# The high part of the gate weights: from ScalarE's cast to GpSimd's multiplication by ones

## The chip, the cores and the metric

The kernel runs on one core of a Trainium2 chip. The metric is the time of the whole program on the device in microseconds, the median of several runs. A profile records one execution of it.

## What is computed

One layer of a transformer-like trunk, 512 latent tokens and 256 context tokens, width 2048, all in float32: an adaLN modulation, one input projection that feeds four token mixers (neighbourhood attention, a bidirectional Mamba-2 scan, grouped-query attention, a Fourier mixing), their merge, and an expert-choice mixture of 16 experts. The change lies in the merge:

```python
def merge(branches, gates_raw, w_branch, w_out):
    g = jax.nn.sigmoid(gates_raw).reshape(..., N_BRANCH, D_MODEL)
    y = g[..., 0, :] * (branches[0] @ w_branch[0])
    for i in range(1, N_BRANCH):
        y = y + g[..., i, :] * (branches[i] @ w_branch[i])
    return y @ w_out
```

`gates_raw` is the last part of the projection `h @ w_in`: 4 branches of 2048 columns each, of a weight with 2048 rows.

## The kernel before

The gate stage makes, for 16 column tiles of 128 and 4 branches, 64 **blocks**. Its loop `Fori(0, KT // 2)` runs 8 times over 8 blocks (`b` from 0 to 7), each engine with its own copy of the loop; semaphores tie them together. All pairs of buffers are taken in turn, by `k = b % 2`.

A float32 product is made of three faster ones in the type `float32r`. A weight w is rounded to a high part, the rest w - high is the low part, and `products` (L702 to L704) issues three matmuls: high by high, high weight by low input, low weight by high input. So each weight tile needs two passes of an elementwise engine: one that writes the high part, one that subtracts it.

Per block n, in the order in which each engine meets it:

- **SP** (the queue of loads): L421 loads `w_raw`, 1 MB of the gate's weights, two blocks at a time; it waits for `gw_lo` of the block two before, the last reader of the buffer. Then for each of the two blocks L426 (`b_ada_row`), L427 (`w_branch_sb`), and L429, which loads `w_ada_sb`, 1 MB of adaLN weights. `w_ada_sb` has one buffer only, so L429 waits until the block before has read it (`ada_tap`). SP takes its instructions strictly in order.
- **ScalarE**: L1080 casts `w_branch_sb` to its high part; L1083 takes the sigmoid of the gate product; L1086 casts `w_raw` of block **n + 2** to `w_hi`; L1089 copies a row to `ada_stage`, which L1091 sends out.
- **GpSimd** (POOL): L1688, `w_lo` = `w_raw` - `w_hi`, which counts `gw_lo` up.
- **VectorE** (DVE): L1407, the low part of `w_branch_sb`; then 16 instructions, L1413 and 15 times L1416, that sum `w_ada_sb` times the vector SiLU(c) into `ada_acc`, each waiting for the one before; then L1420, gate times branch, once the branch product is finished, and L1424 or L1427, the sum over branches.
- **TensorE**: 48 matmuls of the gate product (waits for `gw_lo`; counts `gate_ps`), 12 of the branch product (waits for `wb_lo`; counts `br_ps`), then L770 and L771, four small ones that sum `ada_acc` over partitions (wait for the block's `ada_tap`).

ScalarE's condition for the cast of block n + 2 is that the gate product of block n is done (`gate_ps`), since that product has read the buffer of `w_hi`. For blocks 0 and 1 the casts (L1064) stand ahead of the neighbourhood attention, `attend(na)`, which runs just before the gate stage. After it comes a barrier (`meet`), then the subtractions of these two blocks.

Earlier, for the 12 weight tiles of the neighbourhood attention's own projection, the kernel has GpSimd do both passes (`split`): `high` (L1642) writes the high part as w times a tile of ones, L1651 subtracts.

In attention VectorE makes a row's maximum (L1365, L1367), ScalarE the exponential (L1040), VectorE divides by the sum (L1374, a `tensor_scalar` from SBUF to SBUF), TensorE transposes and multiplies.

Of the kernel before, what the change touches and what calls it, by code (L numbers as in the profile page):

```python
# [26 lines left out]
KT = D // P  # L27
# [44 lines left out]
def build_layer(nc, a, out):  # L72

    with ExitStack() as ctx:
        base = (nc.sbuf_base + 63) // 64 * 64

        def at(name, offset, shape, dtype=F32):
            return nc.alloc_sbuf_tensor_at(name, shape, dtype, offset=base + offset)

        def sem(name):  # L80
            return ctx.enter_context(nc.semaphore(name))
# [87 lines left out]
        RAW = at("w_raw", M_HT + 32768, [P, 2, KT, P])  # L169
        WLO = at("w_lo", M_RING + 32768, [P, 2, KT, P], F32R)  # L170
        WHI = at("w_hi", M_RING + 49152, [P, 2, KT, P], F32R)
# [83 lines left out]
        NBLK = 12  # L255
# [12 lines left out]
        def slot_filled(eng, load):  # L268
# [34 lines left out]
        raw_in, ada_in = [sem("raw_in0"), sem("raw_in1")], sem("ada_in")  # L303
        gate_ps, gate_set, br_ps, gated, yt_add, ada_tap, ada_ps, stage_set, w_hi, w_lo, gw_lo, hh_hi, hh_lo = (
            sem(n) for n in ("gate_ps", "gate_set", "br_ps", "gated", "yt_add", "ada_tap", "ada_ps",
                             "stage_set", "w_hi", "w_lo", "gw_lo", "hh_hi", "hh_lo"))
# [58 lines left out]
        def meet(eng, who):  # L365

            k = rounds["n"][who] = rounds["n"].get(who, 0) + 1
            eng.drain().then_inc(arrive, 1)
            eng.wait_ge(arrive, 4 * k)
# [536 lines left out]
        def _(act):  # L906
# [117 lines left out]
            def attend(s):  # L1024
                def head_out(h):
                    act.wait_ge(att_pv, s.h + h + 1)
                    act.copy(OT[:, s.o, h, :], PS[:, 6, :]).then_inc(att_out, 1)

                for n in range(HEADS * NT + 2):
                    if n < HEADS * NT:  # L1030
                        act.wait_ge(att_mx, s.u + n + 1)
                        pr = s.p[:, n % 3, :]
                        if s.bias is None:
                            if n >= 3:
                                act.wait_ge(att_pT, s.u + n - 2)
                            src = PS[:, 2 * (n % 2):2 * (n % 2) + 2, :].rearrange("p a b -> p (a b)")[:, 0:NA_ALL]
                            sc = SCALE
                        else:
                            src, sc = pr, 1.0
                        act.activation(pr, src, ACT.Exp, bias=s.st[:, 1, n:n + 1], scale=sc,  # L1040
                                       accum_out=s.st[:, 2, n:n + 1]).then_inc(att_exp, 1)
                    if n >= 2:
                        m = n - 2
                        h, t = divmod(m, NT)
                        if t == 0 and h:
                            head_out(h - 1)
                        act.wait_ge(att_pT, s.u + m + 1)
                        act.copy(s.pt[:, 4:6, t * P:(t + 1) * P],
                                 PS[:, 5, 0:256].rearrange("p (a b) -> p a b", a=2)).then_inc(att_pT_act, 1)
                head_out(HEADS - 1)  # L1050
# [8 lines left out]
                act.wait_ge(proj_done, nav_done(t))  # L1059
                act.copy(NV[:, t, :], PS[:, 2 + t, :]).then_inc(evac[0], 1)  # L1060
            meet(act, "act")
            for k in range(2):
                act.wait_ge(raw_in[k], 16 * (NBLK // 2 + 1))
                act.copy(WHI[:, k, :, :], RAW[:, k, :, :]).then_inc(w_hi, 1)  # L1064
            attend(na)
            meet(act, "act")

# [4 lines left out]
                act.sem_inc(y_out[k], 16)  # L1072
            for i in range(NB):
                act.copy(OTHI[:, i, :, :], OT[:, i, :, :]).then_inc(hh_hi, 1)
            def gate_blocks(q, final):
                for b in range(8):
                    n, k = 8 * q + b, b % 2
                    act.wait_ge(wb_in[k], 64 * q + 16 * (b // 2 + 1))
                    act.wait_ge(br_ps, n + 1)
                    act.copy(WBHI[:, k, :, :], WB[:, k, :, :]).then_inc(wb_hi, 1)  # L1080
                    act.wait_ge(gate_ps, n + 1)
                    act.wait_ge(yt_add, n + 1)
                    act.activation(SG[:, k, :], PS[:, k, :], ACT.Sigmoid).then_inc(gate_set, 1)  # L1083
                    if not (final and b >= 6):
                        act.wait_ge(raw_in[k], 64 * q + 16 * ((b + 2) // 2 + 1 + NBLK // 2))
                        act.copy(WHI[:, k, :, :], RAW[:, k, :, :]).then_inc(w_hi, 1)  # L1086
                    act.wait_ge(ada_ps, n + 1 + 2)
                    act.wait_ge(stage_out[k], 64 * q + 16 * (b // 2 + 1))
                    act.copy(STAGE[0:1, k, :], PS[0:1, 4 + k, 0:P]).then_inc(stage_set, 1)  # L1089
                    act.wait_ge(stage_set, n + 1 + 2)  # L1090
                    act.dma_start(ada_dram.rearrange("(a n) -> a n", a=1)[:, bass.ds(n * P, P)],  # L1091
                                  STAGE[0:1, k, :]).then_inc(stage_out[k], 16)
                    if b % 4 == 3:
                        j = b // 4
                        act.wait_ge(yt_add, n + 1 + 2)
                        act.dma_start(y_dram[bass.ds(2 * q + j, 1), :, :].rearrange("a p n -> p (a n)"),
                                      YS[:, j, :]).then_inc(y_out[j], 16)

            with act.Fori(0, KT // 2 - 1) as q:
                gate_blocks(q, False)  # L1100
            gate_blocks(KT // 2 - 1, True)
            meet(act, "act")

            def squares(c):
# [481 lines left out]
        def _(pool):  # L1586
# [15 lines left out]
            n = 0  # L1602
# [36 lines left out]
            def high(w, raw, k, count):  # L1639

                pool.wait_ge(raw_in[k], 16 * count)
                tt(w, raw, ones.unsqueeze(1).to_broadcast([P, KT, P]), ALU.mult).then_inc(w_hi, 1)  # L1642

            def split(n):

                k = n % 2
                if n >= 2:
                    pool.wait_ge(proj_done, blk_done(n - 2))
                high(WHI[:, k, :, :], NRAW[k][:, :, :], k, n // 2 + 1)
                pool.wait_ge(w_hi, n + 1)  # L1650
                tt(WLO[:, k, :, :], NRAW[k][:, :, :], WHI[:, k, :, :].bitcast(F32), ALU.subtract).then_inc(w_lo, 1)  # L1651
# [11 lines left out]
            def load_bias(h):  # L1663
                for rr in range(2):
                    pool.dma_start(NBIAS[rr * GRID_W:(rr + 1) * GRID_W, h % 2, :, :],
                                   a["rpb_win"][:, h, 1 - rr:16 - rr, :]).then_inc(bias_in, 16)
# [6 lines left out]
            for h in range(HEADS):  # L1673
                if h >= 2:
                    pool.wait_ge(att_raw, NT * (h - 1))
                    load_bias(h)
                    pool.wait_ge(bias_in, 32 * (h + 1))
                tt(NBIAS[:, h % 2, :, :], NBIAS[:, h % 2, :, :],
                   CST[:, K_NAM:K_NAM + GRID_W].unsqueeze(1).to_broadcast([P, 15, GRID_W]), ALU.add).then_inc(bias_set, 1)
                if h == 1:  # L1680
                    for n in range(6, NBLK):
                        split(n)
                    meet(pool, "pool")
            meet(pool, "pool")

            def low(k, count):
                pool.wait_ge(w_hi, count)
                tt(WLO[:, k, :, :], RAW[:, k, :, :], WHI[:, k, :, :].bitcast(F32), ALU.subtract).then_inc(gw_lo, 1)  # L1688
# [3 lines left out]
            with pool.Fori(1, 32) as q:  # L1692
                for k in range(2):
                    n = 2 * q + k
                    low(k, n + 1 + NBLK)
            meet(pool, "pool")

# [97 lines left out]
```

## Time and profile before

| | |
|---|---|
| median of 3 runs | 3588.09 us (3584.7 to 3591.35) |
| the profiled execution | 3588.09 us, span 3586.2 us |
| TensorE busy | 3051.3 us (85%) |
| VectorE busy | 1308.0 us (36%) |
| ScalarE busy | 504.1 us (14%) |
| GpSimd busy | 523.9 us (15%) |
| gate stage | about 1058 to 2320 us |
| granted clock of TensorE over the span | 0.923 of full speed |

The span is the time from the first to the last instruction in the profile. An engine's busy time counts instructions that compute, not its waits, though an instruction that has been issued and is held up counts as busy.

### The profile page before, as it was taken

The numbers are of one execution on the slowest core, as the hardware profiler recorded it, in microseconds if no ns is written. First come the engines' busy times: TensorE is split into PE (matmuls) and PEld (weight loads), VectorE is DVE, ScalarE is ACT, GpSimd is POOL, SyncE is SP. The second block draws the span as 40 slices with busy tenths as digits, with TensorE's granted clock in tenths as the row PEclk, the third lists the DMA queues.
The fourth block names the chain that finished last, engine by engine and source line by source line (L and its number), as shares of the span: only waits on it lengthen the run. The fifth ranks groups of instructions, "written<-read, shape, count | busy, mean of one in ns | idle before, by whom it ended". The sixth has DMA issues, their size and how long they took to land.

```text
span 3586.2 us, 32027 instructions
## 1 busy us (share of the span) xinstructions
PE 3051.3 (85%) x12106; PEld 1845.6 (51%) x12106; DVE 1308.0 (36%) x2080; ACT 504.1 (14%) x720; POOL 523.9 (15%) x173
## 2 busy tenths in 40 slices
PE   4799998789877878887887888799599999999996
PEld 3454544357546666666665666588233333333332
DVE  1121143720175565565556556533501210120112
ACT  2110112110031211121121111122100000000001
POOL 0000120625322222222222222100100000000000
PEclk7699999899998888998998899899799999999999
DMA  7911300212114544544454454452499999999997
GB/s 264 287 47 47 106 15 30 77 38 60 54 29 119 136 108 123 138 117 126 122 132 108 123 143 112 145 200 71 177 422 394 407 422 406 407 406 422 399 407 296
DMA packets 447710, 685.08 MB, mean 191 GB/s; under 512 B 8160, under 2 KB 377184, under 8 KB 395808
## 3 DMA queue, kind: packets, MB, share of 16 engines
q1 hardware_dynamic: 441712, 666.74, 52.9%
q0 software_dynamic: 1488, 9.57, 0.8%
q10 hardware_dynamic: 4448, 7.90, 0.6%
q8 instruction: 45, 0.74, 0.1%
q14 instruction: 17, 0.14, 0.0%
HBM read 672.08 MB, written 12.09 MB: 191 GB/s over the span
## 4 chain that ended last, share of the span: by engine, by line
PE 48%; DMA 22%; DVE 19%; issue 7%; ACT 2%; SPq 1%; POOL 1%; ACTq 0%; DVEq 0%; POOLq 0%; PEldq 0%
DVE ada_acc L1416 13%; PE ps L855 9%; DMA w_raw<-in_w_in 8%; PE ps L531 6%; PE ps L885 6%; PE ps L534 5%; DMA w_ada_sb<-in_w_ada 5%; DMA ring<-in_w_up 5%; PE ps L895 3%; PE ps L832 3%; DMA ring<-in_w_ada 2%; PE ps L788 2%; PE ps L790 2%; PE ps L789 2%; PE ps L651 1%
## 5 line engine op out<-in xcount | busy, mean ns | idle before, releaser
L702 PE MATMUL ps<-h_hi,w_hi 128*128 128x512 f32 x1152 | 489.7, 425 | 15.0 <-POOL w_lo L1651 8.9
L1416 DVE SCALAR_TENSOR_TENSOR ada_acc<-w_ada_sb,csil,ada_acc 128x128 f32<-128x128 f32 x960 | 467.6, 487 | 34.1
L703 PE MATMUL ps<-h_lo,w_hi 128*128 128x512 f32 x1152 | 477.2, 414 | 0.0
L855 PE MATMUL ps<-ring,xs_t 128*64 128x512 f32 x2048 | 447.0, 594 | 32.6 <-DMA ring<-in_w_up 31.4
L704 PE MATMUL ps<-h_hi,w_lo 128*128 128x512 f32 x1152 | 473.6, 411 | 0.0
L1688 POOL TENSOR_TENSOR w_lo<-w_raw,w_hi 128x2048 fp32r<-128x2048 f32 x64 | 294.2, 4597 | 975.4 <-ACT w_hi L1086 929.7
L855 PEld LDWEIGHTS ps<-ring,xs_t 128*64 128x64 f32 x2048 | 144.6, 137 | 333.5 <-issue 276.1
L702 PEld LDWEIGHTS ps<-h_hi,w_hi 128*128 128x128 f32 x1152 | 234.9, 204 | 78.5 <-issue 13.4
L704 PEld LDWEIGHTS ps<-h_hi,w_lo 128*128 128x128 f32 x1152 | 233.2, 202 | 53.2
L703 PEld LDWEIGHTS ps<-h_lo,w_hi 128*128 128x128 f32 x1152 | 235.2, 204 | 48.8
L1407 DVE TENSOR_TENSOR w_branch_lo<-w_branch_sb,w_branch_hi 128x512 fp32r<-128x512 f32 x64 | 144.9, 2264 | 268.9 <-ACT w_branch_hi L1080 268.9
L885 PE MATMUL ps<-ring,hid_t 128*64 128x512 f32 x1024 | 222.8, 593 | 13.2 <-DMA ring<-in_w_down 7.6
L770 PE MATMUL ps<-ada_acc,cst 128*128 128x128 f32 x128 | 37.6, 387 | 220.7 <-DVE ada_acc L1416 220.7
L1548 DVE TENSOR_TENSOR hid<-hid,ps 128x1024 f32<-128x1024 f32 x8 | 9.8, 1221 | 469.3 <-PE ps L855 469.3
L531 PE MATMUL ps<-hT,ring 128*128 128x512 f32 x384 | 168.7, 598 | 1.4 <-DVE hT L1191 1.4
L534 PE MATMUL ps<-ring,hT 128*128 128x512 f32 x384 | 166.6, 593 | 0.0
L885 PEld LDWEIGHTS ps<-ring,hid_t 128*64 128x64 f32 x1024 | 74.7, 137 | 156.1 <-issue 142.1
L770 PEld LDWEIGHTS ps<-ada_acc,cst 128*128 128x128 f32 x128 | 28.0, 249 | 236.6 <-DVE ada_acc L1416 230.6
L1086 ACT CAST w_hi<-w_raw 128x2048 fp32r<-128x2048 f32 x62 | 118.2, 1906 | 208.8 <-DMA w_raw<-in_w_in 208.8
L895 PE MATMUL ps<-xs,p_gate_t 128*128 128x512 f32 x256 | 116.8, 616 | 20.8 <-DVE xs L1560 20.8
L531 PEld LDWEIGHTS ps<-hT,ring 128*128 128x128 f32 x384 | 73.5, 192 | 89.6 <-issue 87.2
L534 PEld LDWEIGHTS ps<-ring,hT 128*128 128x128 f32 x384 | 72.4, 190 | 88.0 <-issue 87.9
(336 smaller groups left out, 3435.9 us busy)
## 6 DMA issues: line engine op xcount, KB each, us to landing
ring<-in_w_gate SPq DMA_DIRECT2D x64, 2048.0 KB, 13.1
ring<-in_w_up SPq DMA_DIRECT2D x64, 2048.0 KB, 16.4
ring<-in_w_down SPq DMA_DIRECT2D x64, 2048.0 KB, 25.7
w_raw<-in_w_in SPq DMA_DIRECT2D x64, 1024.0 KB, 9.2
w_ada_sb<-in_w_ada SPq DMA_DIRECT2D x64, 1024.0 KB, 6.0
ring<-in_w_ada SPq DMA_DIRECT2D x16, 2048.0 KB, 18.0
ring<-in_w_in SPq DMA_DIRECT2D x12, 2048.0 KB, 9.5
w_branch_sb<-in_w_branch SPq DMA_DIRECT2D x64, 256.0 KB, 4.7
```

Of the source, the lines that this page charges most:

```text
L531: mm = pe.matmul(o, w, x, start=k == 0, stop=k == KT - 1)
L534: mm = pe.matmul(o, token_cols(k, gr["t"])[:, 0, :], RING[:, s:s + 2, k, :], start=k == 0, stop=k == KT - 1)
L702: pe.matmul(o, w_hi_, hi, start=start, stop=False)
L703: pe.matmul(o, w_hi_, lo, start=False, stop=False)
L704: return pe.matmul(o, w_lo_, hi, start=False, stop=stop)
L855: mm = pe.matmul(PS[64 * e:64 * e + 64, 2 * (l // 8) + half, :], XST[:, k, 64 * e:64 * e + 64], w[:, e, kk, half * 512:(half + 1) * 512], ...
L885: mm = pe.matmul(PS[64 * e:64 * e + 64, c, :], HIDT[:, f, 64 * e:64 * e + 64], w[:, e, c * 512:(c + 1) * 512], start=f == 0, stop=f == FF ...
L895: pe.matmul(PS[:, 4 + g % 4, :], PGT[:, t * P:(t + 1) * P], XS[:, c * 512:(c + 1) * 512], start=True, stop=True).then_inc(sc_ps, 1)
L1086: act.copy(WHI[:, k, :, :], RAW[:, k, :, :]).then_inc(w_hi, 1)
L1407: tt(WBLO[:, k, :, :], WB[:, k, :, :], WBHI[:, k, :, :].bitcast(F32), ALU.subtract).then_inc(wb_lo, 1)
L1416: stt(ADACC[:, k, :], w, col, ADACC[:, k, :], ALU.mult, ALU.add).then_inc(ada_tap, 1)
L1688: tt(WLO[:, k, :, :], RAW[:, k, :, :], WHI[:, k, :, :].bitcast(F32), ALU.subtract).then_inc(gw_lo, 1)
```

## The change

For all 64 blocks the high part is written by GpSimd's `high` in place of ScalarE's cast. ScalarE's casts L1064 and L1086 go, and its loop needs no separate last turn. GpSimd writes the high parts of blocks 0 and 1 at the end of what it does beside `attend(na)`, ahead of the barrier. In the loop, for block n from 2 on, it waits for `br_ps` to reach n + 1 (the branch product of block n - 2 is done; `br_ps` starts at 2), then for `raw_in`, writes the high part, and subtracts as before.

```diff
@@ -1059,9 +1059,6 @@
             meet(act, "act")
-            for k in range(2):
-                act.wait_ge(raw_in[k], 16 * (NBLK // 2 + 1))
-                act.copy(WHI[:, k, :, :], RAW[:, k, :, :]).then_inc(w_hi, 1)
             attend(na)
             meet(act, "act")
 
@@ -1072,7 +1069,7 @@
-            def gate_blocks(q, final):
+            with act.Fori(0, KT // 2) as q:
                 for b in range(8):
...
@@ -1081,9 +1078,6 @@
                     act.activation(SG[:, k, :], PS[:, k, :], ACT.Sigmoid).then_inc(gate_set, 1)
-                    if not (final and b >= 6):
-                        act.wait_ge(raw_in[k], 64 * q + 16 * ((b + 2) // 2 + 1 + NBLK // 2))
-                        act.copy(WHI[:, k, :, :], RAW[:, k, :, :]).then_inc(w_hi, 1)
                     act.wait_ge(ada_ps, n + 1 + 2)
...
@@ -1095,10 +1089,6 @@
-            with act.Fori(0, KT // 2 - 1) as q:
-                gate_blocks(q, False)
-            gate_blocks(KT // 2 - 1, True)
             meet(act, "act")
@@ -1681,6 +1671,8 @@
                         split(n)
                     meet(pool, "pool")
+            for k in range(2):
+                high(WHI[:, k, :, :], RAW[:, k, :, :], k, NBLK // 2 + 1)
             meet(pool, "pool")
@@ -1692,6 +1684,8 @@
             with pool.Fori(1, 32) as q:
                 for k in range(2):
                     n = 2 * q + k
+                    pool.wait_ge(br_ps, n + 1)
+                    high(WHI[:, k, :, :], RAW[:, k, :, :], k, q + 1 + NBLK // 2)
                     low(k, n + 1 + NBLK)
             meet(pool, "pool")
```

`high` itself is unchanged:

```python
def high(w, raw, k, count):
    pool.wait_ge(raw_in[k], 16 * count)
    tt(w, raw, ones.unsqueeze(1).to_broadcast([P, KT, P]), ALU.mult).then_inc(w_hi, 1)
```

## Rows read from the trace of the kernel before

**Rows 1.** The page: busy time by engine, and the chain by line.
```profile
PE 3051.3 (85%) x12106; PEld 1845.6 (51%) x12106; DVE 1308.0 (36%) x2080; ACT 504.1 (14%) x720; POOL 523.9 (15%) x173
...
DVE ada_acc L1416 13%; PE ps L855 9%; DMA w_raw<-in_w_in 8%; PE ps L531 6%; PE ps L885 6%; PE ps L534 5%; DMA w_ada_sb<-in_w_ada 5%; DMA ring<-in_w_up 5%; PE ps L895 3%; PE ps L832 3%; DMA ring<-in_w_ada 2%; PE ps L788 2%; PE ps L790 2%; PE ps L789 2%; PE ps L651 1%
```

**Rows 2.** Waits, 1100 to 2270 us: waiter, releaser: total us, times, longest.
```profile
DVE w_branch_lo L1407 <- ACT w_branch_hi L1080: 248.9, 59, 7.0
...
PE ps L770 <- DVE ada_acc L1416: 210.7, 30, 7.2
ACT w_hi L1086 <- DMA w_raw<-in_w_in: 193.6, 30, 7.4
```

**Rows 3.** Timeline of one pair: start, duration, engine, instruction, [idle before, releaser].
```profile
1604.44 3.95 DVE L1407 TENSOR_TENSOR w_branch_lo<-w_branch_sb,w_branch_hi 128x512 fp32r<-128x512 f32 x1 [5.28 <-ACT w_branch_hi L1080]
...
1608.62 9.89 DVE L1416 SCALAR_TENSOR_TENSOR ada_acc<-w_ada_sb,csil,ada_acc 128x128 f32<-128x128 f32 x15
...
1624.65 5.78 DVE L1416 SCALAR_TENSOR_TENSOR ada_acc<-w_ada_sb,csil,ada_acc 128x128 f32<-128x128 f32 x15
...
1601.24 1.91 ACT L1086 CAST w_hi<-w_raw 128x2048 fp32r<-128x2048 f32 x1 [5.69 <-DMA w_raw<-in_w_in]
...
1640.15 1.91 ACT L1086 CAST w_hi<-w_raw 128x2048 fp32r<-128x2048 f32 x1 [6.37 <-DMA w_raw<-in_w_in]
...
1603.23 4.61 POOL L1688 TENSOR_TENSOR w_lo<-w_raw,w_hi 128x2048 fp32r<-128x2048 f32 x1 [26.75 <-ACT w_hi L1086]
1611.93 4.50 POOL L1688 TENSOR_TENSOR w_lo<-w_raw,w_hi 128x2048 fp32r<-128x2048 f32 x1 [4.09 <-ACT w_hi L1086]
...
1618.54 0.55 SPq L429 DMA_DIRECT2D w_ada_sb<-in_w_ada  x1
...
1631.25 1.70 SPq L421 DMA_DIRECT2D w_raw<-in_w_in  x1
```

**Rows 4.** By line: count: ns minimum/median/maximum, first and last start us.
```profile
L1416 DVE SCALAR_TENSOR_TENSOR ada_acc<-w_ada_sb,csil,ada_acc x960: 350/352/4654, 1076.6 to 2309.9; 128x128 f32<-128x128 f32 x192
...
L1688 POOL TENSOR_TENSOR w_lo<-w_raw,w_hi x64: 4492/4600/6650, 1058.1 to 2277.5; 128x2048 fp32r<-128x2048 f32 x64
...
L1642 POOL TENSOR_TENSOR w_hi<-na_raw,cst x12: 4640/4664/4932, 701.2 to 935.2; 128x2048 fp32r<-128x2048 f32 x12
```

**Rows 5.** Timeline in the first attention, GpSimd's `high` and VectorE's L1374.
```profile
701.17 4.83 POOL L1642 TENSOR_TENSOR w_hi<-na_raw,cst 128x2048 fp32r<-128x2048 f32 x1
...
703.39 3.04 DVE L1374 TENSOR_SCALAR pg<-pg,sg 128x768 f32<-128x768 f32 x1
...
722.23 0.62 DVE L1374 TENSOR_SCALAR pg<-pg,sg 128x768 f32<-128x768 f32 x1
```

**Rows 6.** Timeline of the last pair of blocks, which has neither cast nor subtraction.
```profile
2284.51 0.55 SPq L429 DMA_DIRECT2D w_ada_sb<-in_w_ada  x1
...
2302.32 0.25 ACT L1089 COPY ada_stage<-ps 1x128 f32<-1x128 f32 x1 [2.75 <-PE ps L771]
...
2303.59 0.69 DVE L1407 TENSOR_TENSOR w_branch_lo<-w_branch_sb,w_branch_hi 128x512 fp32r<-128x512 f32 x1 [0.41 <-ACT w_branch_hi L1080]
2304.20 0.28 DVE L1413 TENSOR_SCALAR ada_acc<-w_ada_sb,csil 128x128 f32<-128x128 f32 x1
...
2316.26 0.69 DVE L1420 TENSOR_TENSOR gate<-gate,ps 128x512 f32<-128x512 f32 x1 [5.97 <-PE ps L704]
```

**Rows 7.** Timeline at the start of the second attention, `attend(na)`.
```profile
970.21 0.15 DVE L1367 TENSOR_SCALAR sn<-sn 128x1 f32<-128x1 f32 x1
...
974.04 1.90 ACT L1064 CAST w_hi<-w_raw 128x2048 fp32r<-128x2048 f32 x1 [11.18 <-DMA w_raw<-in_w_in]
...
979.09 0.93 ACT L1040 ACTIVATE pn<-pn,sn 128x768 f32<-128x768 f32 x1
...
1010.23 2.20 POOL L1678 TENSOR_TENSOR n_bias<-n_bias,cst 128x960 f32<-128x960 f32 x1 [3.41 <-DMA n_bias<-in_rpb_win]
```

**Rows 8.** Stretch after TensorE's wait: length, PE busy (count), PEclk, DMA, GB/s.
```profile
1618.50:1624.00 5.50, 5.43 (x13) 0.50 0.76 223
```

## The prediction

> **What bounds the kernel now.** I read the page first [rows 1]. TensorE is busy for 85% of the span, yet the largest entry of the chain that ended last is a line of VectorE, L1416, with 13%. The change touches one stage, the gate stage (some 1058 to 2320 us), so all that follows is read there. The list of waits of that stage [rows 2] says that every second block TensorE waits some 7 us for L1416, that ScalarE waits for the load of `w_raw` before every second cast, and that VectorE waits for ScalarE's `w_branch_hi`. TensorE, with the highest busy share, is not what sets the pace; a ring through all the engines is.
>
> The timelines of one pair of blocks [rows 3] show that ring. I call the even block of a pair e and the odd one o, and the 16 instructions L1413 and L1416 of a block its taps. Count from the moment the taps of o end, which is when SP issues `w_ada_sb` for e of the next pair (1618.54). The taps of e run when that has landed, and then SP issues the two `w_raw` loads, at 1631.25 (+12.7). The first one lands and the cast starts at 1640.15 (+21.6). In program order the cast stands ahead of `ada_stage` and `w_branch_hi` on ScalarE, so these wait for it, and with them L1407 and the taps of o. One pair earlier the same place reads: cast at 1601.24, L1407 at 1604.44, taps from 1608.3 to 1618.5. The ring's mean period is (2284.51 - 1618.54) / 17 pairs = 39.17 us [rows 3, 6].
>
> The second thing to see in [rows 3] is what GpSimd does to VectorE. L1407 takes 3.95 us (0.69 where GpSimd rests, [rows 6]), and it ends 0.5 us after GpSimd's op of 1603.23 has ended. The fifteen L1416 that begin at 1608.62 need 9.89 us, the fifteen at 1624.65 only 5.78, or 0.385 each; the difference is one GpSimd op (1611.93, 4.50 us). The median L1416 takes 0.352 us and the longest 4.654 [rows 4], which is one GpSimd op. So VectorE stands still while GpSimd works, and GpSimd's op (4492 ns at least, 4600 in the median) is not lengthened noticeably. GpSimd wins its turn between two L1416, in the middle of the stream.
>
> **The change, part by part.**
>
> *ScalarE loses 64 casts* of 1.9 us [rows 3, 7], 122 us. ScalarE is not short of time, so the sum gives this nothing by itself. What it is worth is its place: `ada_stage`, `w_branch_hi`, L1407 and the taps of o no longer wait for `w_raw`. How soon they then start can be read from the last pair, which has no casts and no GpSimd op even before the change [rows 6]: `w_ada_sb` issued at 2284.51, `ada_stage` at 2302.32 (+17.8), taps of o from 2304.20 (+19.7), the branch product of o finished at 2316.26 (+31.75, when L1420 starts).
>
> *GpSimd gains 64 multiplications by ones* (`high`, L1642). The stage before runs the same form 12 times: median 4.664 us [rows 4], so 298 us more of GpSimd. For blocks 2 to 63 each is followed by the old subtraction of 4.6 us. A pair now has four GpSimd ops, 18.5 us, instead of two. Does `high` stop VectorE too? The trace shows no `high` over an L1416. It shows it over L1374 in attention: with `high` of 701.17 running, L1374 takes 3.04 us and ends 0.4 us after it; without GpSimd it takes 0.62 [rows 5]. I take it that L1416 is stopped the same way, since both GpSimd ops read two operands in SBUF and the subtraction does stop L1416. The bound from below (`high` stops nothing) is the first rival.
>
> The Trainium skill, page "SBUF — State Buffer", section "Who interferes with whom", says that a VectorE instruction with two SBUF inputs contends with any GpSimd instruction that reads SBUF, and that the loser blocks for the whole instruction. By that rule `high` stops L1416 and the sum below stands; were `high` exempt, the sum would be the first rival's. The rule speaks against this change.
>
> *The wait of `high`* is on `br_ps` where the cast waited for `gate_ps`: some 2.8 us of products later. For e that costs nothing: the branch product of e ends about +17.3, before `w_raw` lands at +21.6. For o it decides: `w_raw` of o has long landed, so `high` of o starts when the branch product of o ends, +31.8.
>
> *The new ring, step by step.* Taps of o start at +19.7. Until +21.6 about 6 of the 16 are through (0.3 us, then 0.385 each, one in flight). Then `high` and the subtraction of the next e take 4.66 + 4.6 = 9.3 us; one L1416 slips in between them and costs GpSimd some 0.3, so until +31.2. Up to +31.8 or so two or three more get through. Then `high` and the subtraction of the next o, to about +41.5, again with one slipping in. Ten taps are through by then and one more finishes right after; the remaining five take 1.9 us. End at about +43.8. That is 4.6 us more than 39.17. GpSimd ops for blocks 2 to 63 make 31 pairs: 31 x 4.6 = +143 us.
>
> What is late next: TensorE waits for the taps of o from +31.8 to +43.8, 12 us instead of 7. It comes back at 1.2 GHz (granted clock 0.50) for 5.5 us as it already does after each such wait [rows 8], so no new cost is booked. Bounds of the period: if all but one of the taps were through by +41.5 it would be 41.9 (+85 us over 31 pairs); if the first GpSimd couple came ahead of all the taps (L1407 included, it is stopped too) it would be 46.6 (+230 us), the second rival. I stay at 43.8 because the last pair and the landing of `w_raw` fix both times that it hangs on.
>
> *The first two blocks.* Before, attention (`attend(na)`) had on ScalarE two casts ahead of it that waited for `w_raw`: VectorE's L1367 was done at 970.36, the first L1040 came at 979.09 [rows 7]. That wait goes: -8.8 us. In exchange GpSimd runs two `high` right after its last bias op (1010.23 + 2.20) in the middle of attention, 9.3 us. There only L1374 is stopped, as in [rows 5]: each `high` can cost the 2.4 us that it costs there, from below nothing. I take 2.3 us together, as the first falls over one L1374 and the second ends about when the next is due. Net -6.5; bounds -9 and -4. Both `high` end well before the barrier, so the two subtractions after it start as before.
>
> *Covered edits.* `WHI` and `WLO` of the next e are ready at +31.2, before TensorE asks at +44; those of o at +41.5, needed some 18 us later. SP's `w_raw` loads wait for `gw_lo` of the previous o, done 2 us before the taps end and 15 us before the load is issued. If that cover went, each microsecond would count once a pair. The first `wo_raw` load waits for the last subtraction but stands behind the last `w_ada_sb` on SP, which comes later still.
>
> *Sum.* 143 - 6.5 = +136 us on 3588.09 us, the profiled execution's own time (span 3586.2 and 1.9 around it), which is also the median of the runs. 3588 + 136 = 3724 us.
>
> **The rivals.**
>
> *`high` does not stop the taps (faster).* Then the taps of o run from +19.7 to +25.8 under `high`, the subtraction of e falls on an idle VectorE, and TensorE's own work sets the pace: 31.8 us a pair as in the last one [rows 6], or about 32 with what is left of the subtractions. (39.17 - 32) x 31 = 222 us less, with 6.5 us at the start: 3360 us. It decides as soon as the taps of o end before +31.8. For it: the trace never shows L1416 under `high`. Against it: [rows 5], and the fact that operand and engine are the same as in the op that does stop it. 10%.
>
> *Gain and loss cancel.* The 5 us that VectorE waits for ScalarE today pay for the new stops, if several L1416 slip in at each GpSimd op: 39.2 a pair, 3582 to 3595 us. Nothing in [rows 3] shows more than one slipping in. 3%.
>
> *The couple of e comes ahead of all the taps (slower still).* If after 12 us of idling TensorE stays at 1.2 GHz some 3 us longer than the 5.5 of [rows 8], the branch product of e ends about +20, L1407 meets `high` at +21.6, and the period becomes 46.6: 3588 + 230 - 6.5 = 3811 us. Against it: [rows 8] after 6.6 us of idle show no hint of a growing delay. 10%.
>
> *Fewer stops than counted.* Period 41.9: 3588 + 85 - 7 = 3666 us. 7%.
>
> **How the numbers follow.** My forecast, a period of 43 to 45 us, has 70%; its own range is 3695 to 3765. The likeliest value is 3724. The range has to take in the bounds 41.9 and 46.6, 3665 to 3812; outside lie the two cases that are not slower, 13%, and a little beyond. About 0.2% (7 us) is what a measurement of this kernel can tell from no change. Faster 0.10, within it 0.03, slower 0.87.
>
> **What the changed profile would show.** L1642 has 76 instructions at about 4.66 us, and L1086 is gone. L1407 is back at 0.7 us and waits for `w_branch_hi` far less; mean L1416 rises from 487 ns to some 900, since four GpSimd ops a pair fall on its 30 instructions where one did. TensorE's wait at L770 goes from 7 to 12 us every second block. `w_ada_sb` issues of even blocks stand 43.8 us apart. The first L1040 of the second attention comes 9 us sooner. Wrong in its step: if L1416 keeps its mean, `high` does not stop it; if the waits at L770 vanish, the first rival holds; if L1407 is still near 4 us, the third does.

## The result, and the profile after

| | before | after |
|---|---|---|
| median | 3587.03 us (3584.7 to 3591.35, 4 runs) | 3706.88 us (3702.98 to 3709.9, 4 runs) |
| span of the profiled execution | 3586.2 us | 3703.7 us |

The ratio is 1.033 (95% interval 1.0316 to 1.0344): 120 us slower. The forecast was 3724 us, 136 us slower, in a range of 3665 to 3812.

The page of the changed kernel, to be held against [rows 1] (line numbers have moved: the taps are now L1403 and L1406, `w_branch_lo` is L1397, `high` L1632, the subtraction L1680, the casts of `w_branch` L1077, `ada_stage` L1083):

```profile
PE 3045.2 (82%) x12106; PEld 1845.7 (50%) x12106; DVE 1606.1 (43%) x2080; ACT 391.6 (11%) x658; POOL 817.8 (22%) x237
...
DVE ada_acc L1406 19%; PE ps L855 8%; PE ps L531 6%; PE ps L885 6%; PE ps L702 5%; PE ps L534 5%; PE ps L703 5%; PE ps L704 5%; DMA ring<-in_w_up 5%; PE ps L895 3%; PE ps L832 3%; DMA ring<-in_w_ada 2%; PE ps L788 2%; PE ps L790 2%; PE ps L789 2%
...
L1406 DVE SCALAR_TENSOR_TENSOR ada_acc<-w_ada_sb,csil,ada_acc 128x128 f32<-128x128 f32 x960 | 863.9, 900 | 34.1
```

VectorE executes the same 2080 instructions and is busy 298 us longer, as much as GpSimd gained (294 us). The chain through the taps has grown from 13% to 19%, and `w_raw`'s load, 8% of it before, is gone from it. The waits of the gate stage (1100 to 2400 us), against [rows 2]:

```profile
PE ps L770 <- DVE ada_acc L1406: 351.5, 31, 12.5
...
DVE w_branch_lo L1397 <- ACT w_branch_hi L1077: 92.9, 60, 4.0
```

VectorE's wait for ScalarE has shrunk from 249 to 93 us: the casts did stand in the way. TensorE's wait for the taps has grown from 211 to 352 us, 11.3 us each. One pair in the timeline, against [rows 3]; its taps begin at 1642.31:

```profile
1641.70 0.69 DVE L1397 TENSOR_TENSOR w_branch_lo<-w_branch_sb,w_branch_hi 128x512 fp32r<-128x512 f32 x1 [0.55 <-ACT w_branch_hi L1077]
...
1642.63 22.74 DVE L1406 SCALAR_TENSOR_TENSOR ada_acc<-w_ada_sb,csil,ada_acc 128x128 f32<-128x128 f32 x15
...
1671.59 5.78 DVE L1406 SCALAR_TENSOR_TENSOR ada_acc<-w_ada_sb,csil,ada_acc 128x128 f32<-128x128 f32 x15
...
1642.81 4.68 POOL L1632 TENSOR_TENSOR w_hi<-w_raw,cst 128x2048 fp32r<-128x2048 f32 x1 [23.35 <-DMA w_raw<-in_w_in]
1647.56 4.60 POOL L1680 TENSOR_TENSOR w_lo<-w_raw,w_hi 128x2048 fp32r<-128x2048 f32 x1
1654.22 4.49 POOL L1632 TENSOR_TENSOR w_hi<-w_raw,cst 128x2048 fp32r<-128x2048 f32 x1 [2.06 <-PE ps L704]
1658.79 4.49 POOL L1680 TENSOR_TENSOR w_lo<-w_raw,w_hi 128x2048 fp32r<-128x2048 f32 x1
...
1665.40 0.55 SPq L429 DMA_DIRECT2D w_ada_sb<-in_w_ada  x1
```

Fifteen taps take 22.74 us with four GpSimd ops over them and 5.78 with none: each op costs the taps (22.74 - 5.78) / 4 = 4.24 us. Below, a **stop** is one such case: an instruction of VectorE held up while a GpSimd op runs. Where they fall can be seen when the same fifteen are counted in stretches cut at GpSimd's ops. Columns: length, VectorE busy in L1406 (instructions; one that crosses a cut counts in both stretches), granted clock, DMA.

```profile
1642.81:1647.50 4.69, 4.66 (x2) 1.00 0.91 220
1647.50:1652.20 4.70, 4.67 (x2) 1.00 0.00 0
1652.20:1654.20 2.00, 1.82 (x6) 1.00 0.00 0
1654.20:1658.72 4.52, 4.49 (x2) 0.72 0.00 0
1658.72:1663.30 4.58, 4.54 (x2) 0.50 0.00 0
1663.30:1665.35 2.05, 1.87 (x6) 0.50 0.00 0
```

While a GpSimd op runs, VectorE ends the one instruction that was stopped before and is stopped in the next; in each free gap of 2 us it does five. The granted clock falls to 0.50, the 1.2 GHz level, in TensorE's wait and starts the next block from there.

From the first to the last pair the issues of `w_ada_sb` for even blocks stand at 1102.77 and 2399.82, thirty pairs, 43.24 us each; before, at 1109.50 and 2284.51, 39.17 each. That makes 122 us. The spans differ by less, 117.5 us: the stage started 8.6 us sooner (its first subtraction at 1049.48; 1058.1 in [rows 4]), and what stands ahead of the first of these pairs and behind the last grew by 2 us each.

A stretch of taps with four stops is 1642.31 to 1665.37, 23.06 us, so its start lies on average 43.24 - 23.06 = 20.2 us behind the end of the odd taps before. It isn't the same in every pair: the starts go round in threes, and TensorE's clock goes with them. Three pairs that follow each other: the odd taps end at the issues of 1621.57, 1665.40 (shown above) and 1707.86, and the next odd taps begin at 1642.31, 1684.77 and 1728.14, which is 20.7, 19.4 and 20.3 us later. Below them stands TensorE in the 5.6 us behind each of these ends and in the stretch up to its next wait (length, PE busy, granted clock, DMA):

```profile
1621.57 0.55 SPq L429 DMA_DIRECT2D w_ada_sb<-in_w_ada  x1
...
1642.31 0.28 DVE L1403 TENSOR_SCALAR ada_acc<-w_ada_sb,csil 128x128 f32<-128x128 f32 x1
...
1684.77 0.28 DVE L1403 TENSOR_SCALAR ada_acc<-w_ada_sb,csil 128x128 f32<-128x128 f32 x1
...
1707.86 0.55 SPq L429 DMA_DIRECT2D w_ada_sb<-in_w_ada  x1
...
1728.14 0.28 DVE L1403 TENSOR_SCALAR ada_acc<-w_ada_sb,csil 128x128 f32<-128x128 f32 x1
...
1621.54:1627.14 5.60, 5.55 (x14) 0.50 0.84 227
1627.14:1640.00 12.86, 12.86 (x55) 0.93 0.46 124
1665.40:1671.00 5.60, 5.58 (x16) 0.61 0.81 219
1671.00:1683.00 12.00, 12.00 (x54) 1.00 0.47 132
1707.85:1713.45 5.60, 5.57 (x14) 0.50 0.84 224
1713.45:1726.00 12.55, 12.55 (x56) 0.97 0.45 118
```

How the stage came to start sooner, against [rows 7]:

```profile
969.23 0.93 ACT L1040 ACTIVATE pn<-pn,sn 128x768 f32<-128x768 f32 x1 [7.59 <-DVE sn L1357]
...
998.89 2.20 POOL L1668 TENSOR_TENSOR n_bias<-n_bias,cst 128x960 f32<-128x960 f32 x1 [3.30 <-DMA n_bias<-in_rpb_win]
1001.06 9.64 POOL L1632 TENSOR_TENSOR w_hi<-w_raw,cst 128x2048 fp32r<-128x2048 f32 x2
```

### The profile page after: what moved, and what is told of

Its sections match the earlier page's. It is cut to its first block, busy times and chain, and to the rows that moved or that the text cites. A ratio compares the mean times of both kernels' runs of the same rounds, so it can differ in the third digit from the quotient of the medians.

```text
span 3703.7 us, 32159 instructions
## 1 busy us (share of the span) xinstructions
PE 3045.2 (82%) x12106; PEld 1845.7 (50%) x12106; DVE 1606.1 (43%) x2080; ACT 391.6 (11%) x658; POOL 817.8 (22%) x237
## 4 chain that ended last, share of the span: by engine, by line
PE 62%; DVE 25%; DMA 9%; issue 2%; ACT 2%; POOL 1%; ACTq 0%; SPq 0%; DVEq 0%; POOLq 0%; PEldq 0%
DVE ada_acc L1406 19%; PE ps L855 8%; PE ps L531 6%; PE ps L885 6%; PE ps L702 5%; PE ps L534 5%; PE ps L703 5%; PE ps L704 5%; DMA ring<-in_w_up 5%; PE ps L895 3%; PE ps L832 3%; DMA ring<-in_w_ada 2%; PE ps L788 2%; PE ps L790 2%; PE ps L789 2%
## 5 line engine op out<-in xcount | busy, mean ns | idle before, releaser
L1406 DVE SCALAR_TENSOR_TENSOR ada_acc<-w_ada_sb,csil,ada_acc 128x128 f32<-128x128 f32 x960 | 863.9, 900 | 34.1
L1632 POOL TENSOR_TENSOR w_hi<-w_raw,cst 128x2048 fp32r<-128x2048 f32 x64 | 293.9, 4593 | 766.1 <-DMA w_raw<-in_w_in 733.3
L1680 POOL TENSOR_TENSOR w_lo<-w_raw,w_hi 128x2048 fp32r<-128x2048 f32 x64 | 293.0, 4580 | 43.6 <-ACTq L368 38.8
L1410 DVE TENSOR_TENSOR gate<-gate,ps 128x512 f32<-128x512 f32 x64 | 43.8, 684 | 178.1 <-PE ps L704 178.1
L1550 DVE TENSOR_TENSOR xs<-ps,gate_row 128x512 f32<-128x512 f32 x32 | 19.9, 683 | 224.9 <-PE ps L885 224.9
```

The source lines that it names most:

```text
L1406: stt(ADACC[:, k, :], w, col, ADACC[:, k, :], ALU.mult, ALU.add).then_inc(ada_tap, 1)
```

## The experiments

All times were taken beside runs of the kernel before, whose medians were 3579.7, 3579.9 and 3580.9 us in the three groups of experiments; it is the ratios that are to be compared. "Ring theory" is the prediction's account: the pair takes as long as the ring through `w_raw`, ScalarE, `w_branch_lo` and the taps, and each GpSimd op over the taps lengthens it by a stop. Times below count from the end of the taps of an odd block, as in the prediction.

**Is it ScalarE's order that held the old kernel back? (late_cast)** All casts on ScalarE; the even block's moves behind `w_branch_hi` of the odd block.

```diff
                     act.copy(WBHI[:, k, :, :], WB[:, k, :, :]).then_inc(wb_hi, 1)
+                    if b % 2 and not (final and b == 7):
+                        act.wait_ge(raw_in[0], 64 * q + 16 * ((b + 1) // 2 + 1 + NBLK // 2))
+                        act.copy(WHI[:, 0, :, :], RAW[:, 0, :, :]).then_inc(w_hi, 1)
...
-                    if not (final and b >= 6):
+                    if b % 2 and not (final and b == 7):
                         act.wait_ge(raw_in[k], 64 * q + 16 * ((b + 2) // 2 + 1 + NBLK // 2))
```

> All casts stay on ScalarE, as before the change; only the cast of the even block moves behind w_branch_hi of the odd block in ScalarE's program. Ring theory: the old kernel's pair of 39.2 us holds some 5 us in which VectorE waits for ScalarE, which waits for w_raw. With that gone the taps of the odd block run from +19.5 and meet one subtraction at most, so that they end before the branch product of that block, and TensorE sets the pace: 29 to 32 us a pair, about 8.5 us less over 31 pairs, 3320 us (3280 to 3370). Rival, that ScalarE's order is worth nothing because the stops by GpSimd decide: 3570 to 3590 us.

Measured: 3290.98 us, ratio 0.9191 (0.9176 to 0.9207), 289 us faster, within the range expected. In the timeline the cast now waits 6 us for `w_raw`, and nothing behind it is due before it ends (the next, the sigmoid, waits 1.79 us more for its product):

```profile
1619.65 0.62 ACT L1080 CAST w_branch_hi<-w_branch_sb 128x512 fp32r<-128x512 f32 x1 [0.49 <-ACT ada_stage L1092]
1626.35 1.91 ACT L1083 CAST w_hi<-w_raw 128x2048 fp32r<-128x2048 f32 x1 [6.08 <-DMA w_raw<-in_w_in]
```

and from 1300 to 1900 us TensorE is busy for 98% of the time, at full clock. Columns: length, then busy (instructions) of PE, PEld, DVE, ACT, POOL, then granted clock, DMA share, GB/s:

```profile
1300.00:1900.00 600.00, 589.73 (x2569) 477.66 (x2568) 457.46 (x761) 147.81 (x172) 185.57 (x41) 0.99 0.63 162
```

A pair takes (1884.20 - 1138.83) / 25 = 29.8 us. TensorE sets the pace.

**What is the part ahead of the stage worth? (start_only)** Blocks 0 and 1 as in the change, the loop as before.

```diff
-            for k in range(2):
-                act.wait_ge(raw_in[k], 16 * (NBLK // 2 + 1))
-                act.copy(WHI[:, k, :, :], RAW[:, k, :, :]).then_inc(w_hi, 1)
             attend(na)
...
+            for k in range(2):
+                high(WHI[:, k, :, :], RAW[:, k, :, :], k, NBLK // 2 + 1)
             meet(pool, "pool")
```

> Only blocks 0 and 1 take the multiplication on GpSimd (beside attention); the loop is that of before. Ring theory: ScalarE's wait of 8.8 us ahead of attention goes, two stops of VectorE in attention cost about 2, so 6 to 8 us less: 3580 us. Rival, that the stops eat the gain: 3587 us.

Measured: 3571.92 us against 3579.72, ratio 0.9977 (0.9968 to 0.9987): 8 us faster, at the upper end of the 6 to 8 us of the ring theory.

**Which of the two ops of a pair costs? (even_on_pool2, odd_on_pool2)** The multiplication on GpSimd for blocks of one parity only, the cast on ScalarE for the other; blocks 0 and 1 as in the change. The loop of the even version; the odd one has the parities exchanged.

```diff
-                    if not (final and b >= 6):
+                    if b % 2 == 1 and not (final and b >= 6):
                         act.wait_ge(raw_in[k], 64 * q + 16 * ((b + 2) // 2 + 1 + NBLK // 2))
...
                     n = 2 * q + k
-                    low(k, n + 1 + NBLK)
+                    if k == 0:
+                        pool.wait_ge(br_ps, n + 1)
+                        pool.wait_ge(raw_in[k], 16 * (q + 1 + NBLK // 2))
+                        tt(WHI[:, k, :, :], RAW[:, k, :, :], ones.unsqueeze(1).to_broadcast([P, KT, P]),
+                           ALU.mult).then_inc(lf_set, 1)
+                        pool.wait_ge(lf_set, q + NT)
+                    else:
+                        pool.wait_ge(w_hi, q + NBLK + 2)
+                    tt(WLO[:, k, :, :], RAW[:, k, :, :], WHI[:, k, :, :].bitcast(F32), ALU.subtract).then_inc(gw_lo, 1)
```

> In the loop only even blocks take the multiplication on GpSimd, odd ones keep ScalarE's cast; blocks 0 and 1 as in the change. Ring theory: GpSimd's couple of the even block from +21.5 to +30.9, the subtraction of the odd one from +31.5 to +36, taps end at about +38.5, 0.7 us less than before a pair: with the start some 30 us below before, 3555 us. Rival, that each added GpSimd operation costs its share of the 120 us: 60 us above before, 3640 us.

> In the loop only odd blocks take the multiplication on GpSimd, even ones keep ScalarE's cast; blocks 0 and 1 as in the change. Ring theory: cast at +21.5, subtraction +23.4 to +28, taps of the odd block from +28.8, the odd couple from +31.8 to +41 stops them, end at about +43, 3.9 us more than before a pair: 115 us above before, 3697 us, as much as the whole change. Rival, that each added operation costs its share: 60 us above, 3640 us.

Measured: even 3578.01 us, ratio 0.9993 (0.9983 to 1.0002); odd 3700.46 us, ratio 1.0345 (1.0328 to 1.0363). So the rival, equal shares, falls: moving the odd multiplication alone loses as much as the whole change, and moving the even one alone loses nothing. The even version missed its 3555 us: it is level with before where 25 us less were expected. The mean pair of its trace is 39.17 us, that of start_only, whose loop is the old one, 38.94: the loop lost some 7 us, most of the 8 gained at the start. In the pair shown the taps start 0.7 us before GpSimd, not 2 us earlier, and have three stops of about 4.3 us:

```profile
1629.71 18.66 DVE L1413 SCALAR_TENSOR_TENSOR ada_acc<-w_ada_sb,csil,ada_acc 128x128 f32<-128x128 f32 x15
...
1630.06 4.64 POOL L1697 TENSOR_TENSOR w_hi<-w_raw,cst 128x2048 fp32r<-128x2048 f32 x1 [24.34 <-DMA w_raw<-in_w_in]
1634.77 4.61 POOL L1702 TENSOR_TENSOR w_lo<-w_raw,w_hi 128x2048 fp32r<-128x2048 f32 x1
1641.02 4.49 POOL L1702 TENSOR_TENSOR w_lo<-w_raw,w_hi 128x2048 fp32r<-128x2048 f32 x1 [1.64 <-ACT w_hi L1083]
```

and for the odd version the cast is back in its old place, `w_branch_lo` is stopped as it was before, and the taps have two stops:

```profile
1645.03 3.93 DVE L1404 TENSOR_TENSOR w_branch_lo<-w_branch_sb,w_branch_hi 128x512 fp32r<-128x512 f32 x1 [5.69 <-ACT w_branch_hi L1077]
...
1649.20 14.07 DVE L1413 SCALAR_TENSOR_TENSOR ada_acc<-w_ada_sb,csil,ada_acc 128x128 f32<-128x128 f32 x15
```

The start of the odd taps and the number of stops in them explain all four. These are means over the thirty full pairs of each trace; the sum is the start, 6.1 us of taps and 4.24 us a stop:

| | start | stops | sum | pair measured |
|---|---|---|---|---|
| before | +28.9 | 1 | 39.2 | 39.2 |
| odd | +28.7 | 2 | 43.3 | 43.1 |
| even | +20.2 | 3 | 39.0 | 39.2 |
| whole change | +20.2 | 4 | 43.3 | 43.2 |

So the even multiplication isn't free. It releases the odd `w_branch_hi` (8.7 us gained) and pays with two stops more (8.5 us): its own, and that of the even subtraction, which before fell on `w_branch_lo`, ahead of the taps. The odd multiplication releases nothing and adds one stop. The expectation for the even version had the same three stops; it had the taps start at +19.7, 0.5 us too early.

**What is ScalarE's release worth inside the change? (twice_low)** The kernel before, with each subtraction in the gate stage done twice: GpSimd as busy as in the change, the casts where they were.

```diff
                 pool.wait_ge(w_hi, count)
+                tt(WLO[:, k, :, :], RAW[:, k, :, :], WHI[:, k, :, :].bitcast(F32), ALU.subtract).then_inc(lf_set, 1)
+                pool.wait_ge(lf_set, count - NBLK + NT)
                 tt(WLO[:, k, :, :], RAW[:, k, :, :], WHI[:, k, :, :].bitcast(F32), ALU.subtract).then_inc(gw_lo, 1)
```

> The old kernel, casts on ScalarE, but GpSimd subtracts twice in a row for every block, so it is busy as long as in the changed kernel. Ring theory: taps of the odd block start late as before the change (cast +21.5, two subtractions to +32.7, two more to +41.9, taps end at about +47), 8 us more a pair: 265 us above before, 3850 us. So the release of ScalarE inside the change is worth some 140 us. Rival, that only GpSimd's busy time counts and the release is worth nothing: the time of the changed kernel, 3707 us.

Measured: 3850.35 us, ratio 1.0763 (1.0745 to 1.0781), the ring theory's figure. GpSimd's second time over costs 7.6%, and the release of ScalarE (with the start of attention) gives back more than half of that, down to 3.3%. In this kernel even the first tap, a TENSOR_SCALAR, is stopped:

```profile
1626.21 4.62 DVE L1413 TENSOR_SCALAR ada_acc<-w_ada_sb,csil 128x128 f32<-128x128 f32 x1
1630.87 14.09 DVE L1416 SCALAR_TENSOR_TENSOR ada_acc<-w_ada_sb,csil,ada_acc 128x128 f32<-128x128 f32 x15
```

The same sum holds: odd taps from +28.6 on average and three stops give 47.4 us, and 47.4 us is the mean pair of this trace.

**Is it the wait for the branch product? (gate_wait)** The changed kernel, waiting for the gate product.

```diff
-                    pool.wait_ge(br_ps, n + 1)
+                    pool.wait_ge(gate_ps, n - 1)
                     high(WHI[:, k, :, :], RAW[:, k, :, :], k, q + 1 + NBLK // 2)
```

> The changed kernel, with the multiplication of block n waiting for the gate product of block n - 2 in place of its branch product. Even blocks wait for the load anyway, odd ones for GpSimd's own subtraction of the even block, which ends at +30.9, 0.4 us before the branch product: 0 to 20 us less than the changed kernel, 3695 us. Rival, that this wait is what costs the 120 us: near 3590 us.

Measured: 3703.38 us, ratio 1.0352 (1.0334 to 1.0369), which overlaps the change's own 1.0316 to 1.0344: no effect that can be measured. In its trace the odd multiplication follows the even subtraction at once, 1.1 us earlier on average than in the change, and 15 taps still take 22.60 us with four stops.

**Is it GpSimd's total, or where it falls? (tap_wait)** The changed kernel with one more wait: the odd multiplication begins only after the taps of the odd block before.

```diff
                     pool.wait_ge(br_ps, n + 1)
+                    if k:
+                        pool.wait_ge(ada_tap, 16 * n)
                     high(WHI[:, k, :, :], RAW[:, k, :, :], k, q + 1 + NBLK // 2)
```

> The changed kernel, with one wait more: GpSimd begins the multiplication of an odd block only when VectorE has ended the taps of the odd block before. All four GpSimd operations of a pair remain. Ring theory: the taps of the odd block end at about +34 or earlier in place of +42.4, the odd couple runs while VectorE waits for w_ada_sb or works on the even block, which has slack; the pair falls below the 39.2 us of before, to 32 to 35 us: 3400 us (3340 to 3480). Rival, that it is GpSimd's total time (18.5 us of stops a pair) that costs: no less than the changed kernel, 3707 us or more because of the added wait.

Measured: 3499.46 us, ratio 0.9771 (0.9755 to 0.9788). An added wait makes the changed kernel 5.4% faster (0.9771 against 1.033), and faster than the kernel before, with all of GpSimd's work still there. So the place decides, not the total; but the size was missed, 3499 for 3400. The trace says why:

```profile
1608.93 4.55 DVE L1417 TENSOR_TENSOR y_sum<-y_sum,gate 128x512 f32<-128x512 f32 x1
1613.40 5.08 DVE L1397 TENSOR_TENSOR w_branch_lo<-w_branch_sb,w_branch_hi 128x512 fp32r<-128x512 f32 x1
1618.40 0.28 DVE L1403 TENSOR_SCALAR ada_acc<-w_ada_sb,csil 128x128 f32<-128x128 f32 x1
...
1630.63 14.28 DVE L1406 SCALAR_TENSOR_TENSOR ada_acc<-w_ada_sb,csil,ada_acc 128x128 f32<-128x128 f32 x15
...
1608.32 0.55 SPq L429 DMA_DIRECT2D w_ada_sb<-in_w_ada  x1
...
1644.95 0.56 SPq L429 DMA_DIRECT2D w_ada_sb<-in_w_ada  x1
```

The odd couple now stops `y_sum` and `w_branch_lo`, which I had left out, so the taps of the even block begin at +10.1, not at +5.9, and the next `w_raw` and everything after it come later; the pair takes 36.6 us.

**Does the stop hang on VectorE's second operand in SBUF? (psum_taps)** The changed kernel with the running sum of the taps in PSUM; the last of the 16 writes `ada_acc` in SBUF. Every GpSimd op stays.

```diff
+                        acc = PS[:, 6 + k, 0:P]
                         if c == 0:
-                            ts(ADACC[:, k, :], w, col, None, ALU.mult).then_inc(ada_tap, 1)
+                            ts(acc, w, col, None, ALU.mult).then_inc(ada_tap, 1)
                         else:
                             dve.wait_ge(ada_tap, 16 * n + 16 + c)
-                            stt(ADACC[:, k, :], w, col, ADACC[:, k, :], ALU.mult, ALU.add).then_inc(ada_tap, 1)
+                            to = ADACC[:, k, :] if c == KT - 1 else acc
+                            stt(to, w, col, acc, ALU.mult, ALU.add).then_inc(ada_tap, 1)
```

> The changed kernel, but the running sum of the taps lies in PSUM (banks 6 and 7, free in this stage) and only the last of the 16 writes SBUF, so that L1406 has one SBUF input. Theory that the stop hangs on a second SBUF operand of VectorE: the taps run through under GpSimd, TensorE sets the pace, 30 to 32 us a pair, 3315 us (3280 to 3380). Rival, that GpSimd stops any VectorE instruction that touches SBUF, or that this one counts as one of two inputs: 3690 to 3720 us.

Measured: 3329.89 us, ratio 0.9296 (0.9281 to 0.9312). Groups of VectorE in its gate stage (mean ns is the second number after the bar), then the stretch from 1300 to 1900 us with the columns explained above:

```profile
L1408 DVE SCALAR_TENSOR_TENSOR ps<-w_ada_sb,csil,ps 128x128 f32<-128x128 f32 x896 | 319.0, 356 | 32.0
L1397 DVE TENSOR_TENSOR w_branch_lo<-w_branch_sb,w_branch_hi 128x512 fp32r<-128x512 f32 x64 | 147.3, 2302 | 58.2 <-ACT w_branch_hi L1077 58.2
...
1300.00:1900.00 600.00, 567.79 (x2459) 461.90 (x2458) 384.13 (x732) 69.06 (x125) 367.77 (x78) 0.98 0.60 156
```

GpSimd is busy for 61% of that stretch, and a tap takes 356 ns in place of 900. `w_branch_lo`, with both inputs in SBUF, is still stopped. Here the taps run through a subtraction; the last line is the sixteenth tap of all 64 blocks (ns minimum/median/maximum):

```profile
1599.77 0.34 DVE L1404 TENSOR_SCALAR ps<-w_ada_sb,csil 128x128 f32<-128x128 f32 x1
1600.15 5.45 DVE L1408 SCALAR_TENSOR_TENSOR ps<-w_ada_sb,csil,ps 128x128 f32<-128x128 f32 x14
...
1599.38 4.94 POOL L1682 TENSOR_TENSOR w_lo<-w_raw,w_hi 128x2048 fp32r<-128x2048 f32 x1
...
L1408 DVE SCALAR_TENSOR_TENSOR ada_acc<-w_ada_sb,csil,ps x64: 348/348/351, 1072.7 to 2055.1; 128x128 f32<-128x128 f32 x64
```

The edit moves two things for most taps, the running sum that they read and the result that they write. The sixteenth tap tells them apart: it reads the sum from PSUM and writes to SBUF, 31 of the 64 lie wholly inside a GpSimd op, and none takes more than 351 ns. So for L1406 it is the second input in SBUF that makes it stop, not the output.

**A version that beats both (late_cast_start, late_cast_psum).** The first joins late_cast and start_only, the second adds the running sum in PSUM.

> late_cast with blocks 0 and 1 on GpSimd as in start_only. The two gains lie in different stages and add up: 8 us below late_cast, 3283 us. Rival, that they overlap: 3291 us.

> late_cast_start with the taps' running sum in PSUM as well. TensorE is busy for 99% of the gate stage in late_cast already, so freeing VectorE further gives next to nothing: 3270 to 3290 us. Rival, that the stops still cost in late_cast: 3230 to 3260 us.

Measured: 3282.92 us, ratio 0.9164 (0.9148 to 0.9179), and 3270.21 us, ratio 0.9135 (0.912 to 0.915): 311 us below the kernel before. Both forecasts held; in the second TensorE is busy for 595 of 600 us.

## Why the prediction came out as it did

The mechanism was the one forecast, and the time lies in the range; the likeliest value was 17 us too high. Two of its terms missed, with errors of opposite sign: the stops were booked too long, the start of the taps too early. That they partly cancel was luck, and the wait on `br_ps` was given a part that it doesn't have. Point by point:

- **What bounds the kernel**: the ring through `w_raw`, ScalarE's cast, `w_branch_hi`, `w_branch_lo` and the taps. late_cast shows it: the cast of the even block, moved behind `ada_stage` and `w_branch_hi`, gives 8%, with no work less.
- **`high` stops L1406.** Shown in the timeline after, four ops over 15 taps, and mean L1406 of 900 ns as forecast. The first rival (`high` exempt, 3360 us) falls in the trace itself. Its figure is about what psum_taps measured, where the taps are not stopped. The Trainium skill, page "SBUF — State Buffer", section "Who interferes with whom", says that the second SBUF input of a VectorE instruction comes through the read interface it shares with GpSimd, and that with at most one SBUF input, outside the 2-port modes, there is no contention. The trace agrees on both sides: 900 ns with two, 356 ns with one.
- **Start of the taps**: forecast +19.7, read from the last pair of the old kernel. The three pairs shown have +20.7, +19.4 and +20.3, and the mean is +20.2: 0.5 us later than forecast. `w_branch_lo` is at 0.69 us and no longer stopped, as forecast.
- **The term that was mis-sized** is the length of the odd taps with four stops: forecast 24.1 us (19.7 to 43.8), measured 23.06. The prediction had booked GpSimd's ops at their full 4.66 and 4.6 us and 0.3 more for each tap that slips in. In fact a stopped tap is only late, not lost, so a stop costs 4.24, and GpSimd was not lengthened (4.49 for the two odd ops). With 1.0 us less here and 0.5 more at the start, the period came out at 43.24 in the mean, 4.07 more than before and not 4.6: over 31 pairs that is 16 us.
- **The wait on `br_ps` "decides" for odd blocks**: that step failed as put. In gate_wait the wait goes and the time stays. In the change the wait holds GpSimd up by 1.1 us on average (0.1 to 2.1) behind the even subtraction; with it or without it the odd couple falls within the taps, which are stopped four times in all. What decides is that the taps are not over by then.
- **TensorE's return** was booked at no new cost, with the start of the taps taken from the last pair of the old kernel. That pair has a granted clock of 0.53 over the 5.6 us behind TensorE's wait and 1.00 over the next 11.9. The three pairs shown of the change have 0.50, 0.61 and 0.50, then 0.93, 1.00 and 0.97. As an estimate from these rows, (1 - clock) / 0.5 x length, TensorE was at 1.2 GHz for 5.3 us in the last pair and for 7.4, 4.4 and 6.4 us in the three, in the order of their starts +20.7, +19.4 and +20.3. So the third rival's longer stay at 1.2 GHz is there, but small: 2 us once in three pairs, where it needed 3 us in all of them. The taps still start ahead of GpSimd, by 0.5 us (1642.31 against 1642.81) in the pair with the longest stay, and 3811 us falls.
- **The first two blocks**: forecast -6.5 us, start_only measured 8. The first L1040 comes at 969.23 in place of 979.09, of which 1.3 us is this execution being ahead already (the last `na_raw` multiplication starts at 933.9, 935.2 in [rows 4]).
- **Covers**: SP's loads, `wo_raw` and the buffers of `w_hi` held; no wait for `gw_lo` shows up at `w_raw`.

## What to carry to other kernels

Before work is moved to GpSimd, look at what VectorE does in the same stretch: if it is on the path and has two inputs in SBUF, every GpSimd op like those here, which read SBUF, is a stop of nearly the op's length, however idle GpSimd was. A TENSOR_SCALAR from SBUF to SBUF was stopped too (4.62 us in twice_low). Where it must be moved, place it in VectorE's waits, or give one of VectorE's operands a place in PSUM. And look first at what the engine in question does in its program order: here the cast was no load for ScalarE, it only stood before two short instructions that were due earlier, and moving it behind them was worth 8%.

## What the runs showed of the hardware beyond expectation

- A stream of dependent VectorE instructions 0.385 us apart doesn't keep GpSimd out. GpSimd's ops took 4.49 to 4.68 us over the taps and got their turn between two of them; Of two GpSimd ops that follow each other each stopped one tap, and no unstopped tap came in between.
- A tap takes about as long with its running sum in PSUM (356 ns in the mean) as with it in SBUF and GpSimd at rest (median 352 in [rows 4]).
- The first tap, a TENSOR_SCALAR with one tile as its input, was stopped for 4.62 us in twice_low, where it writes to SBUF. In psum_taps it writes to PSUM; 26 of the 64 lie wholly inside a GpSimd op, and none takes more than 355 ns.
